# The first latent block's five input chunks: fetched behind the last expert rows, all five taken by the first token tile

### What is the reference?

```python
def token_block(args):                       # end of the first block (PEER)
    hb, eb, gb = args
    u = jnp.take(u_tab, eb, axis=0)
    act = jax.nn.gelu(jnp.einsum('tkd,td->tk', u, hb), approximate=False)
    vv = jnp.take(v_tab, eb, axis=0)
    return jnp.einsum('tk,tkd->td', gb * act, vv)
...
x = _layer_norm(DEEPNORM_ALPHA * x + (1.0 + g2)[:, None, :] * ffn, ln2_g[l], ln2_b[l])
...
# second block, latent stream
h = modulate(rmsnorm(x, norm_pre_mix[i]), sh1, sc1)
p = h @ w_in[i]                              # 1024 x 1280
q = apply_axial_rope(p[..., :ATTN_WIDTH]...)
k, v = ...                                   # the next 256 columns
u = p[..., kv_hi:]                           # the last 512 columns
attn = windowed_gqa_with_context(q, k, v, kc, vc, sink[i])
four = fourier_mix(u, w_fourier[i])
mix = jnp.concatenate([attn, four], axis=-1) @ w_out[i]
```

### Which lines change?

For the first latent block alone (`l0`), u0 and u1 get places of their own (a stretch of the work area and two gate rows) and are loaded behind q0, q1 and kv. Tile 0 takes all five chunks before TensorE turns to tile 1, and tile 1 takes all five after it. The fetch of q0, and with it everything behind it in SyncE's order, waits until VectorE has finished all but five of its row steps. u1 no longer stands between the two tiles' scores. The second latent block (`l1`) keeps its order.

```diff
+        UW = {"u0": carve(5632, 2048).rearrange("p (k c) -> p k c", k=DC),
+              "u1": GA[:, 3:5, :].rearrange("p g n -> p (g n)").rearrange("p (k c) -> p k c", k=DC)}
...
                     for name in ("q0", "q1", "kv"):
                         w = weight(win[:, :, at[name]:at[name] + 256])
+                        if (name, p) == ("q0", "l0"):
+                            chunks[-1]["rows_first"] = (slots_free, vector_done(len(freed_by)) - 5)
                         b = open_bank((name, p), "A")
                         held.append((name, b, w, chunks[-1]))
                         of_tile(b, w, 0)
+                    if p == "l0":
+                        for i, name in enumerate(("u0", "u1")):
+                            load([(UW[name], win[:, :, at[name]:at[name] + 256])], first_part_in[i])
+                            pe.wait_ge(first_part_in[i], 16 * (len(SECOND) + 1))
+                            b = open_bank((name, p), "A")
+                            held.append((name, b, UW[name], None))
+                            of_tile(b, UW[name], 0)
                     lifted(p, 1)
                     for name, b, w, e in held:
-                        last_read(of_tile(b, w, 1), banks[name, p][0] + 1, e)
-                    todo = ["u0"]
+                        mm = of_tile(b, w, 1)
+                        if e is None:
+                            mm.then_inc(filled, 1)
+                        else:
+                            last_read(mm, banks[name, p][0] + 1, e)
+                    todo = ["u0"] if p == "l1" else []
...
                         if t == 0:
                             channels_dft()
-                            by_tokens(("u1", p), "A", weight(win[:, :, at["u1"]:at["u1"] + 256]), 256, HT)
+                            if p == "l1":
+                                by_tokens(("u1", p), "A", weight(win[:, :, at["u1"]:at["u1"] + 256]), 256, HT)
...
                     n = e["n"]
+                    if "rows_first" in e:
+                        sp.wait_ge(*e["rows_first"])
                     if held_before(n) >= 0:
...
-                    if name == "kv" or not kv_only and (both or name != "u1"):
+                    if name == "kv" or not kv_only and (both or p == "l0" or name != "u1"):
                         copy((name, p), dst, lambda b: two(b[:, :]))
...
-                    copy(("u1", p), UF[:, :, 256:512], lambda b: two(b[:, :]))
+                    if p == "l1":
+                        copy(("u1", p), UF[:, :, 256:512], lambda b: two(b[:, :]))
```

### What does the profiler show before the change?

How to read it: one execution, slowest core, us unless ns; L and a number is a source line. 1 busy time by engine, 2 the same in 40 slices (tenths; PEclk the granted TensorE clock), 3 DMA queues, 4 the chain that set the end, 5 groups by cost and what they waited for, 6 DMA issues and landing times.

```text
span 2769.1 us, 24483 instructions
## 1 busy us (share of the span) xinstructions
PE 1889.1 (68%) x8517; PEld 1371.7 (50%) x8517; DVE 1874.9 (68%) x3412; ACT 404.5 (15%) x904; POOL 1083.9 (39%) x1059
## 2 busy tenths in 40 slices
PE   7988444276654363544535546689439999999998
PEld 5786111265443161134333145564237887478873
DVE  2758998889578979988889997676974342242001
ACT  1321001122103020012111010000104100041000
POOL 2004435577256555755566765555640000000000
PEclk8999555596676675967767878889759999999999
DMA  9629999999899999999999989999963693422443
GB/s 342 226 80 375 399 395 400 332 377 378 324 397 404 399 401 401 350 332 405 404 397 389 358 313 394 392 391 409 354 243 107 218 299 125 163 93 92 152 152 121
DMA packets 357626, 850.48 MB, mean 307 GB/s; under 512 B 23832, under 2 KB 147072, under 8 KB 357376
## 3 DMA queue, kind: packets, MB, share of 16 engines
q0 software_dynamic: 148672, 538.17, 50.7%
q1 hardware_dynamic: 208832, 310.76, 32.1%
HBM read 847.79 MB, written 1.05 MB: 307 GB/s over the span
## 4 chain that ended last, share of the span: by engine, by line
PE 37%; DMA 32%; DVE 14%; issue 11%; POOL 3%; ACT 2%; SPq 1%; DVEq 0%; POOLq 0%; ACTq 0%
PE bank L1137 13%; DMA RING<-in_peer_v,EX 7%; PE bank L1167 6%; DMA W<-in_w_ada 5%; DMA W<-in_ada_w 4%; PE bank L453 3%; DMA RING<-in_peer_u,EX 3%; DMA W<-in_w_gate 3%; DMA WORK<-in_peer_u,EX 3%; DMA W<-in_w_up 3%; PE bank L462 2%; POOL RING L1295 2%; PE bank L1081 2%; DVE ACC L2032 2%; DMA WORK<-in_peer_v,EX 2%
## 5 line engine op out<-in xcount | busy, mean ns | idle before, releaser
L1137 PE MATMUL bank<-HT,W 128*128 128x256 f32 x1984 | 457.5, 395 | 59.9 <-DMA W<-in_w_gate 30.8
L1295 POOL DMA_INDIRECT RING<-in_peer_u,EX x343 | 327.4, 955 | 355.9 <-DVE ACC L2014 224.3
L2014 DVE SCALAR_TENSOR_TENSOR ACC<-RING,hrows 128x1024 bf16<-128x1024 f32 x343 | 407.2, 1218 | 86.1 <-DMA RING<-in_peer_u,EX 80.1
L1295 POOL DMA_INDIRECT RING<-in_peer_v,EX x341 | 382.7, 1122 | 197.1 <-issue 76.4
L1137 PEld LDWEIGHTS bank<-HT,W 128*128 128x128 f32 x1984 | 392.7, 199 | 123.9 <-DMA W<-in_w_gate 34.0
L490 PE MATMUL bank<-W,CACT 128*32 128x512 f32 x544 | 117.1, 959 | 200.1 <-DMA W<-in_w_ada 117.3
L1295 POOL DMA_INDIRECT WORK<-in_peer_v,EX x171 | 196.1, 1147 | 103.0 <-DVE hrows L2032 45.7
L1167 PE MATMUL bank<-W,WORK 128*128 128x512 f32 x528 | 230.2, 599 | 2.4 <-DVE WORK L2716 2.4
L1295 POOL DMA_INDIRECT WORK<-in_peer_u,EX x169 | 160.4, 949 | 168.1 <-DVE ACC L2014 145.7
L2014 DVE SCALAR_TENSOR_TENSOR ACC<-WORK,hrows 128x1024 bf16<-128x1024 f32 x169 | 201.4, 1218 | 33.9 <-DMA WORK<-in_peer_u,EX 33.3
L2032 DVE SCALAR_TENSOR_TENSOR ACC<-RING,ACTS,ACC 128x1024 f32<-128x1024 f32 x155 | 198.5, 1281 | 27.1 <-DMA RING<-in_peer_v,EX 26.6
(11 more groups left out here) (434 smaller groups left out, 2826.1 us busy)
## 6 DMA issues: line engine op xcount, KB each, us to landing
W<-in_ada_w SPq DMA_DIRECT2D x36, 1024.0 KB, 11.7
W<-in_w_gate SPq DMA_DIRECT2D x33, 1024.0 KB, 7.7
W<-in_w_up SPq DMA_DIRECT2D x33, 1024.0 KB, 5.5
W<-in_w_down SPq DMA_DIRECT2D x33, 1024.0 KB, 5.0
W<-in_w_in SPq DMA_DIRECT2D x32, 1024.0 KB, 16.5
W<-in_w_ada SPq DMA_DIRECT2D x32, 1024.0 KB, 17.2
W<-in_peer_wq SPq DMA_DIRECT2D x24, 1024.0 KB, 18.2
W<-in_w_o SPq DMA_DIRECT2D x10, 1024.0 KB, 15.6
```

The costliest lines, as they stand in the source:

```text
L1137: mm = pe.matmul(bs[j][:, g * S:(g + 1) * S], w[:, k, j * P:(j + 1) * P], HT[:, k, :], start=(k == 0 and g == 0), stop=(k == DC - 1 and g ...
L1295: gp.indirect_dma_start(SLOT[g % NS], None, rows, bass.IndirectOffsetOnAxis(EX[:, t, k:k + 1], 0))\
L2014: ve.scalar_tensor_tensor(out=JUNK[:, g % 2, :], in0=SLOT[g % NS], scalar=1.0, in1=HB[:, :], op0=ALU.mult, op1=ALU.mult, accum_out=ACTS[:, ...
```

### How fast was the old version?

| | |
|---|---|
| median of 3 runs | 2772.47 us (2768.51 to 2774.18) |
| span of the profiled execution | 2769.1 us |
| PE busy | 1889.1 us (68%) |
| DVE busy | 1874.9 us (68%) |
| POOL busy | 1083.9 us (39%) |
| HBM read | 847.79 MB, 307 GB/s over the span |

### What happened to the run time?

The edit hardly moved the run time (+0.23%).

| | before | changed |
|---|---|---|
| median of 15 runs each | 2772.47 us | 2778.86 us |
| lowest to highest | 2768.39 to 2781.91 | 2772.99 to 2785.76 |
| span of the profiled execution | 2769.1 us | 2776.4 us |

The ratio is 1.0023, with a 95% interval of 1.0013 to 1.0034: slower, by 6.4 us in the medians. The span of the two profiled executions differs by 7.3 us.

The account below looks back on a forecast made before the run. Between last rows and first latent block's attention it took VectorE, paced by DMA row delivery, then TensorE's projections as the bound. Terms 6.4 - 2.4 - 5 = -1 us gave 2771 us, 2763 to 2779 in 8 of 10 cases.

Parts of the forecast that it names:

- u1 leaving the attention: In the first latent block's attention, where u1 took 6.9 us: its removal counted as only 2.4 us, as scores await VectorE's diagonals.
- the way to a slower kernel: Around the last rows: q0 lands late and earlier rows gain nothing, VectorE setting their pace; about 2780 us, slower chance 0.20.
- The late start: In the projections: q0 lands near 2054.5, first tile ends near 2075, projections end near 2095 instead of 2088.6, 6.4 us later.
- three megabytes leave the stretch in which VectorE waits for rows, of which I expect 5 to reach the last row: In the row stretch before the last row: weights leaving save 7.7 us of transfer at about 400 GB/s, 5 us counted.
- A late last row costs nothing: At the second tile's closing: slack behind the longer first tile absorbs a late last row, costing nothing.
- no change that matters: Whole kernel: forecast 2771 us, with chance 0.53 of staying within 0.2%.

### Why was the prediction wrong?

The prediction's sum was 6.4 us for projections that end later, less 2.4 for u1 leaving the attention, less 5 for rows that arrive sooner: 1 us faster. The kernel became 6.4 us slower. The median of 2778.86 us lies at the upper end of the stated range (2763 to 2779), near the 2780 us of the way to a slower kernel that the prediction named itself: q0 late behind the last rows, and earlier rows that gain nothing because VectorE's own work sets their pace. It gave a slower kernel a chance of 0.20.

**The main cause.** With the fetch held until five row steps are left (the hold), TensorE can begin the first token tile only when q0, the first of the five weight chunks, has landed, at 2058 us, and VectorE has the second tile ready at 2068.4. Five chunks from the low clock take 20.2 us, so the second tile's transposes start 10.1 us after they could. Of that 4.0 us come back (1.1 in transposes and lowering, 2.9 in the second tile) because TensorE then comes to the second tile at the full clock, and 1.0 us because u1 has left the attention: 5.0 us stay in the one pair of profiles and 6.6 us in a second profile of the changed kernel, beside 6.4 us measured. Three runs bear out that it is the work put between q0's landing and the second tile. With the hold, four chunks, and u1 back in the attention, the wait was 4.4 us; from the last row step to the first attention probabilities it took 63.4 us in place of 70.2, with the rows before it as long (218.8 and 218.3 us), and the median was 5.3 us under that of the changed kernel run beside it (ratios to the kernel before 1.0008 and 1.0022, with intervals that overlap). With the same five chunks, opening the hold only after the last row step raised the wait to 13.8 us and the time to 2782.38 us beside 2770.77. With the hold but three chunks, the three took 12.6 us, the second tile waited 0.7 us, and the kernel stood at 1.0004 (0.9992 to 1.0016) of the kernel before.

**The late start was seen, and its size was nearly right.** The prediction had the projections end 6.4 us later. They end 10.0 us later in the profile, of which 3.9 us are the later last row, so 6.0 us are of this term. q0 needed 9.4 us to land beside the last rows (8.1 in the second profile) where some 8 were assumed, and the first tile took 20.2 us where 20.4 were. That the 6.0 and the 6.4 us agree so closely is in part luck: TensorE began the first tile 3.8 us later than the prediction had it (2058.3 us, 2054.5 predicted), and the last row, which decides when the second tile can start, came 3.9 us later too.

**The step that failed: "three megabytes leave the stretch in which VectorE waits for rows, of which I expect 5 to reach the last row".** None did. The two largest groups of waits for rows took 18.8 us before and 18.7 us after. The prediction had taken waits and bytes for neighbours because both lay between 1890 and 2055 us. In the kernel before, the three chunks are fetched late in that stretch (issues on SyncE's queue in two windows, q0 and q1 and then kv: start us, us):

```profile
1945.11 7.24 SPq L1248 DMA_DIRECT2D W<-in_w_in  x2
...
1990.82 0.37 SPq L1248 DMA_DIRECT2D W<-in_w_in  x1
```

Most of the waits come earlier. VectorE's waits for rows before the change, from 1890 to 1945 us and then from 1945 to 1977 (in total, times, longest):

```profile
DVE ACC L2032 <- DMA RING<-in_peer_v,EX: 7.3, 8, 1.5
DVE hrows L2032 <- DMA RING<-in_peer_v,EX: 6.8, 9, 1.4
DVE ACC L2032 <- DMA WORK<-in_peer_v,EX: 4.2, 3, 1.4
DVE hrows L2032 <- DMA WORK<-in_peer_v,EX: 3.3, 4, 1.0
```

```profile
DVE ACC L2032 <- DMA RING<-in_peer_v,EX: 1.2, 3, 0.4
DVE hrows L2032 <- DMA RING<-in_peer_v,EX: 0.8, 2, 0.4
```

That is 21.6 us before the first of the three fetches, 2.0 us beside the first two, and 3.3 us from there to the last row: to gain 5 us, nearly every wait behind 1945 us would have had to go. After the change it was 1.6 us from 1945 to 1977 and 5.3 us from there on. From 1960 to 1976 us, where the load fell most (363 GB/s before, 216 after), VectorE was busy for 15.54 of the 16 us in both kernels.

The rows themselves took no less time. Five profiles have the fetch held until the last five row steps or the last one. In them the stretch from the context stream's normalisation to the last gather's issue, which lost one megabyte of weights, took 69.8 to 71.3 us, and 68.6 us before the change. The stretch from the stage's first row step to that normalisation lost the other two megabytes; it took 139.2 to 145.7 us, and 138.4 before. The prediction priced bytes by the DMA rate, as if the rows were short of that alone. Two other things stand in the changed kernel's trace where the DMA did not set the pace. At 1954 us VectorE waits for the context stream, whatever the rows have gained by then: 2.44 us in the changed kernel (no wait before the change). From 1995 to 2040 us the chain of the changed kernel is GpSimd's (start us, us, what):

```profile
2001.24 1.51 POOL RING L1314
2002.74 0.30 issue
2003.05 0.94 POOL RING L1314
```

It issues one gather after the other, each 0.94 to 1.99 us with 0.30 between, beside VectorE's 1.28 us for a row step. Freed bandwidth did not make either shorter: from 1977 to 2056 us a gather occupied GpSimd for 1.12 us in the mean before the change and 1.16 after.

**u1 was worth 1.0 us, not 2.4.** In the second profile of the changed kernel it was worth nothing (from the key transposes to the first probabilities it took 27.3 us in the first profile and 28.7 in the second, 28.3 before the change). Its removal does let the second tile's first scores run early, but the rest wait for VectorE, whose diagonals (the matrices with which TensorE scales the probabilities) are ready 16.3 us after the last projection, as before. TensorE stands idle for 4.66 us, and its granted clock in the windows of the trace (busy times of PE, PEld, DVE, ACT, POOL, then the clock, the DMA share and GB/s) falls behind that:

```profile
2111.00:2115.00 4.00, 0.00 (x0) 0.00 (x0) 1.56 (x7) 3.81 (x12) 0.00 (x0) 0.99 0.00 0
2115.00:2119.00 4.00, 3.64 (x17) 2.98 (x18) 1.96 (x6) 0.83 (x3) 0.00 (x0) 0.58 0.02 4
```

A clock of 0.50 would be the 1.2 GHz level and 1.00 is 2.4 GHz. The 16 score records behind the idle time took 3.46 us, where they took 2.00 before with u1 in front of them. u1's 6.9 us had filled a place in which TensorE would have waited; they were nearly free there, and in front of the second tile and the scores they were not.

**"A late last row costs nothing"** held for the wait on the second tile: VectorE was ready 10.1 us early. But the hold counts row steps, so a slower row stream also moves q0's fetch, and with it everything behind.

**What stays open.** In the profile the last row ends 3.9 us later than before the change. From the first row step of the stage to the last, all seven profiles of kernels with an edit took longer than the 214.8 us of the one profile before: 218.3 to 218.8 us in the four with the fetch held until five steps are left, 221.7 to 232.4 us in the others. Part of this is scatter from one execution to the next: up to the context stream's normalisation, the six profiles with a held fetch run the same program there, and they took 139.2 to 148.0 us for it. Whether the rest is a cost of the change was not settled. For it speaks the kernel with the hold and three chunks: behind its rows it is 3.3 us shorter than before, and it is not faster (2773.29 us beside 2770.77). Against it speaks that the chain behind the rows already explains 5.0 to 6.6 us of the changed kernel's 6.4 (by the interval 3.6 to 9.4). Nor is it shown that the fetch slows the last rows: the last row step ended 8.1 to 9.3 us after the last gather's issue with the hold at five steps (four profiles), 7.8 before the change and 7.4 with the fetch behind the last row, but also 9.1 without any hold, where no weights were on their way by then. The kernel without the hold measured 1.0016, although its path behind the rows is 1.0 us shorter than before; from the context stream's normalisation to the last gather's issue, where u0 and u1 are now fetched, it took 4.1 us longer.

The forecast of no change that matters therefore missed by its one large credit: without the 5 us its own sum was 4 us slower, with 1.0 in place of 2.4 us for u1 it was 5.4, and 6.4 were measured.

### What carries over to other kernels?

Work that fills a place where an engine would wait is nearly free; before moving it, read how long the engine will stand idle without it, and what the stretch it moves to leaves free. When a fetch is held back to spare another stream, compare the time from its landing to the moment the next stage is ready with the work put behind it: here the room held three chunks and not five. And credit a stream for freed bandwidth only where the chain of waits shows that the DMA sets its pace, not where a share near full stands beside an engine that issues without a pause; and count only the waits that lie beside the bytes that leave, by windows as narrow as the fetches.

### What did the runs show of the hardware that was not expected?

A weight chunk and the row gathers slow each other strongly. q0 (1 MB) landed 5.24 us after its issue behind the last row, 8.1 to 9.4 us after it with five row steps left (four profiles), and TensorE could begin on it after 16.5 us with twenty left. The last gather took 6.05 us where the fetch waited for the last row, and 11.40 us where the fetch was opened at twenty steps. The Trainium skill says in "DMA: Bandwidth & Descriptors", section "Queues, rings and completion order", that each DMA engine goes round-robin between the queue rows that have work, a packet at a time. The traces agree in that both streams are slowed at once, as these times show; the turns themselves no run here shows.

After 4.66 us of idle time in the midst of a busy stretch TensorE's granted clock was 0.58 in the window behind it, and the 16 records there took 1.5 us more than before the change (3.46 and 2.00). In other executions it cost more: the 16 records of the transform behind them took 7.07 us in the first profile of the changed kernel, 7.08 before the change, but 8.12 us in the second profile and 8.00 us with the hold behind the last step.
